# An encoder layer on eight cores: the products beside attention by 32 stationary columns, four side by side

**Profiler page.** The page is one execution under the profiler, slowest core; times in us unless marked ns, Lnnn a source line. Parts: engine busy times, 40 slices in busy tenths (PEclk is TensorE's granted clock), DMA queues, the critical chain, the costliest instruction groups (busy, mean ns, idle before and its releaser), DMA issues.

```text
span 1463.7 us, 24797 instructions; the slowest of 8 cores (1459.8 to 1463.7 us)
## 1 busy us (share of the span) xinstructions
PE 1257.5 (86%) x8207; PEld 485.9 (33%) x8207; DVE 684.8 (47%) x930; ACT 970.3 (66%) x1246; POOL 330.4 (23%) x333
## 2 busy tenths in 40 slices
PE   2799998656276778999998999999799999899995
PEld 1355553212021222333332333333233333344442
DVE  1578773798952323423227342332823412464226
ACT  4444556887998997776667777667778876343214
POOL 1455441212002204100225400122440001140014
PEclk9899999868599999999999999999999999999998
DMA  8624469999600060332221242422143242245441
GB/s 193 128 37 65 73 73 108 108 116 112 89 2 1 1 202 30 99 111 88 95 108 59 73 137 92 169 87 87 58 109 102 87 145 87 99 140 200 144 144 58
DMA packets 45192, 143.32 MB, mean 98 GB/s; under 512 B 13456, under 2 KB 22800, under 8 KB 34192
## 3 DMA queue, kind: packets, MB, share of 16 engines
q1 hardware_dynamic: 32480, 110.29, 22.5%
q0 software_dynamic: 12592, 31.46, 17.6%
HBM read 164.81 MB, written 29.36 MB: 133 GB/s over the span
## 4 chain that ended last, share of the span: by engine, by line
PE 69%; ACT 12%; DVE 8%; issue 7%; DMA 2%; POOL 2%; DVEq 0%; ACTq 0%; SPq 0%; POOLq 0%
PE ps L639 68%; ACT PT L954 6%; ACT lr L954 2%; DVE H L1257 1%; ACT L961 1%; ACT la L954 1%; DMA xT<-xT 1%; DVE dn L1484 1%; DMA tabS<-ropeS 1%; DVE HF L1436 1%; DVE gz L1257 1%; POOL ylq L453 1%; DVE y L1251 1%; POOL sqn L453 0%; POOL sumb L581 0%
## 5 line engine op out<-in xcount | busy, mean ns | idle before, releaser
L954 ACT ACTIVATE PT<-ps,misc 128x1024 bf16<-128x1024 f32 x512 | 536.8, 1123 | 106.8 <-PE ps L639 106.4
L639 PE MATMUL ps<-AT,ring 128*128 128x512 bf16 x1024 | 234.9, 382 | 0.0
L639 PE MATMUL ps<-QT,KT 64*128 64x512 bf16 x1024 | 173.7, 394 | 65.5 <-ACT PT L954 59.8
L639 PE MATMUL ps<-hb,ring 128*128 128x512 bf16 x960 | 224.3, 380 | 1.9 <-DVE gz L1251 1.0
L639 PE MATMUL ps<-PT,VX 128*32 128x512 bf16 x3072 | 219.9, 393 | 0.0
L1251 DVE TENSOR_TENSOR AT<-rl 128x512 bf16<-128x512 f32 x128 | 88.8, 695 | 201.0 <-ACT rl L954 200.3
L1251 DVE TENSOR_TENSOR gz<-ps,rr 128x512 f32<-128x512 f32 x64 | 44.2, 691 | 250.6 <-PE ps L639 248.0
L639 PEld LDWEIGHTS ps<-AT,ring 128*128 128x128 bf16 x1024 | 95.1, 98 | 134.9 <-issue 31.2
L954 ACT ACTIVATE rl<-ps 128x512 f32<-128x512 f32 x128 | 76.5, 597 | 91.3 <-PE ps L639 83.6
L639 PEld LDWEIGHTS ps<-hb,ring 128*128 128x128 bf16 x960 | 87.2, 98 | 130.2 <-issue 37.5
L453 POOL TENSOR_TENSOR ysq<-y 128x512 bf16<-128x512 f32 x16 | 19.2, 1200 | 437.8 <-DVE y L1251 437.8
(11 more groups left out here) (133 smaller groups left out, 1470.9 us busy)
## 6 DMA issues: line engine op xcount, KB each, us to landing
ring<-wbf SPq DMA_DIRECT2D x80, 1024.0 KB, 4.8
wbf<-wst POOLq DMA_DIRECT2D x20, 1024.0 KB, 103.1
H<-xT SPq DMA_DIRECT2D x4, 2048.0 KB, 12.4
xT<-xT POOLq DMA_DIRECT2D x7, 1024.0 KB, 9.5
out<-H SPq DMA_DIRECT2D x24, 256.0 KB, 7.7
wsq<-w_in SPq DMA_DIRECT2D x8, 384.0 KB, 8.8
wsf<-w_in SPq DMA_DIRECT2D x8, 256.0 KB, 9.2
wsg<-w_in SPq DMA_DIRECT2D x8, 256.0 KB, 8.6
```

What stands on the lines that cost most here:

```text
L639: return e.matmul(out, lhsT=lhsT, rhs=rhs, start=start, stop=stop)
L954: return e.activation(out=out, in_=in_, func=func, **kw)
```

**Starting point.**

| what | before |
|---|---|
| time, median of 3 runs | 1483.62 us (1466.15 to 1637.62) |
| profiled execution | 1465.27 us, span of its slowest core 1463.7 us |
| spans of the 8 cores | 1459.8 to 1463.7 us |
| mean granted TensorE clock, per core | 0.944 to 0.948 |
| PE busy | 1257.5 us (86%), 8207 products, as many weight loads |
| ACT busy | 970.3 us (66%) |
| DVE busy | 684.8 us (47%) |
| chain that ended last | PE 69%, ACT 12%, DVE 8% |
| one exp over two score banks, ACT | 1123 ns |
| one relu of a unit, ACT | 597 ns |

**Task.**

```
z = rms_norm(h) @ w_in                         # q (8 heads of 64), k, v (2 heads), xr, xg (512 each)
q, k = axial_rope(rms_norm(q)), axial_rope(rms_norm(k))
y_attn = softmax(q @ k.T * 64**-0.5) @ v       # no mask, 4096 keys
y_lru  = bidirectional_rglru(conv(xr)) * gelu(xg)
h = h + concat(rms_norm(y_attn), rms_norm(y_lru)) @ w_out      # 1024 x 1024
h = h + square(relu(rms_norm(h) @ w_up)) @ w_down              # 1024 x 4096 x 1024
h = h + sigmoid(rms_norm(h) @ w_ple_gate) * (p @ w_ple_proj)   # 1024 x 1024, 256 x 1024
return rms_norm(h)
```

**Change tried.** Units whose slot lies beside attention no longer issue one product with 128x128 weights into a whole PSUM bank. The new helper issues four with 128x32 weights, each with 32 of the 128 columns, the same moving data and 32 of the bank's 128 partitions. The units behind attention keep the full product. Order, waits, semaphores, banks and all other engines are unchanged.

```diff
--- before.py
+++ after.py
@@ -139,6 +139,7 @@
 FOURTH = [u_ for u_ in tail_units(3) if u_[0] != "gap"]
 N_DOWN = sum(1 for u_ in REST if u_[0] == "down")
 LAST = (REST[:4] + FOURTH[:1] + REST[4:N_DOWN] + FOURTH[1:5] + REST[N_DOWN:-1] + FOURTH[5:9] + REST[-1:] + FOURTH[9:])
+BESIDE = {u_ for s_ in SLOTS for u_ in s_}
 UNITS = [u_ for s_ in SLOTS for u_ in s_] + LAST
 
 
@@ -769,6 +770,14 @@
                 i_.then_inc(s_pv, 1)
 
 
+            def mu(u, w, lo, rhs, start, stop):
+
+                if u not in BESIDE:
+                    return mm(FB(u), w.c(lo, lo + 128), rhs, start, stop)
+                for h in range(4):
+                    i_ = mm(PS(BANK[USE[u]], 0, [[1, 512]], p0=32 * h, np_=32), w.c(lo + 32 * h, lo + 32 * h + 32), rhs, start, stop)
+                return i_
+
             def bank_free(k):
 
                 if USE_BEFORE[k] >= 0:
@@ -780,7 +789,7 @@
                 bank_free(USE[u])
                 e.wait_ge(s_ylq, tb + 1)
                 for cc in range(4):
-                    i_ = mm(FB(u), ones.full(), ylq[tb % 2].c(cc * 512, (cc + 1) * 512), cc == 0, cc == 3)
+                    i_ = mu(u, ones, 0, ylq[tb % 2].c(cc * 512, (cc + 1) * 512), cc == 0, cc == 3)
                 i_.then_inc(s_fp, 1)
 
             def assq(tb):
@@ -788,7 +797,7 @@
                 bank_free(USE[u])
                 e.wait_ge(s_ysq, 4 * tb + 4)
                 for g in range(4):
-                    i_ = mm(FB(u), ones.full(), ysq[g].full(), g == 0, g == 3)
+                    i_ = mu(u, ones, 0, ysq[g].full(), g == 0, g == 3)
                 i_.then_inc(s_fp, 1)
 
             def piece(tb, i):
@@ -806,9 +815,9 @@
                     e.wait_ge(s_yan, 4 * tb + 4)
                 o = (d % 4) * 1024
                 for cc in range(4):
-                    mm(FB(u), w.c(o + (4 + cc) * 128, o + (5 + cc) * 128), GX[cc].c(tb * 512, (tb + 1) * 512), cc == 0, False)
+                    mu(u, w, o + (4 + cc) * 128, GX[cc].c(tb * 512, (tb + 1) * 512), cc == 0, False)
                 for g in range(4):
-                    i_ = mm(FB(u), w.c(o + g * 128, o + (g + 1) * 128), yan[g].full(), False, g == 3)
+                    i_ = mu(u, w, o + g * 128, yan[g].full(), False, g == 3)
                 i_.then_inc(s_fp, 1)
 
             def hssq(tb, k):
@@ -816,11 +825,11 @@
                 bank_free(USE[u])
                 if added(tb, k):
                     e.wait_ge(s_hs[k], squares_until(tb, k))
-                    mm(FB(u), ones.full(), sum_b.full(), True, True).then_inc(s_fp, 1)
+                    mu(u, ones, 0, sum_b.full(), True, True).then_inc(s_fp, 1)
                     return
                 for d in range(8):
                     e.wait_ge(s_hs[k], squares_until(tb, k) - 7 + d)
-                    i_ = mm(FB(u), ones.full(), SQ_[tb].c(d * 512, (d + 1) * 512), d == 0, d == 7)
+                    i_ = mu(u, ones, 0, SQ_[tb].c(d * 512, (d + 1) * 512), d == 0, d == 7)
                 i_.then_inc(s_fp, 1)
 
             def up(tb, j):
@@ -831,7 +840,7 @@
                 for c in range(8):
                     if j == 0:
                         e.wait_ge(s_hb, 16 * tb + c + 1)
-                    i_ = mm(FB(u), w.c(o + c * 128, o + (c + 1) * 128), HB_[tb].c(c * 512, (c + 1) * 512), c == 0, c == 7)
+                    i_ = mu(u, w, o + c * 128, HB_[tb].c(c * 512, (c + 1) * 512), c == 0, c == 7)
                 i_.then_inc(s_fp, 1)
 
             def down(tb, d, part):
@@ -844,7 +853,7 @@
                 for j in range(8 * part, 8 * part + 8):
                     if d == 0:
                         e.wait_ge(s_at, 32 * tb + j + 1)
-                    i_ = mm(FB(u), w.c(j * 128, (j + 1) * 128), AT.c(j * 512, (j + 1) * 512), j == 0, j == 31)
+                    i_ = mu(u, w, j * 128, AT.c(j * 512, (j + 1) * 512), j == 0, j == 31)
                 if part == 3:
                     i_.then_inc(s_fp, 1)
 
@@ -866,7 +875,7 @@
                     e.wait_ge(d_pb, 16 * tb + 16)
                     e.wait_ge(d_wp, 16)
                 for c in range(2):
-                    i_ = mm(FB(u), WP.c(d * 256 + c * 128, d * 256 + (c + 1) * 128), pb.c(c * 512, (c + 1) * 512), c == 0, c == 1)
+                    i_ = mu(u, WP, d * 256 + c * 128, pb.c(c * 512, (c + 1) * 512), c == 0, c == 1)
                 i_.then_inc(s_fp, 1)
 
             todo = {"lssq": lssq, "assq": assq, "out": out, "hssq": hssq, "up": up,
```

**Estimate beforehand.** Beside attention TensorE was taken to set the pace. From a clean run of 1466 us, minus 22 for division changes, plus 7 for narrow groups, gave about 1451 us; predicted 1452 us, range 1436 to 1500.

**After the run.** Run time went down by 1.2%.

| | before | after |
|---|---|---|
| median of all runs | 1474.82 us | 1452.78 us |
| lowest run | 1464.72 us | 1447.43 us |
| ratio after / before | | 0.9879, 95% interval 0.9837 to 0.9921 |
| profiled execution, slowest core | 1463.7 us | 1461.6 us |
| profiled execution, core 3 | 1460.8 us | 1441.0 us |

The kernel is 1.1 to 1.2% faster, 16 to 18 us of 1466. In some executions of either kernel two cores or more are granted a lower clock and end late, and the medians and in part the ratio above mix these in; the runs that stand apart from them lie at 1464.7 to 1467.1 us before (median 1465.6) and at 1447.4 to 1454.1 us after (median 1449.3).

What follows compares the result with a forecast made beforehand.

Steps and rivals of the forecast that it cites:

- The price per change, read from starts: Beside attention, each change of the array's division costs 0.10 to 0.12 us; one fewer in 187 slots saves 22 us.
- The split: Unit stretches of sixteen (3.56 us) and eight products (1.83 us) read as 0.216 us each plus 0.10 us once.
- the upper end of its own reading: 0.12 us per change of division, from an estimated 0.10 to 0.12 us, used for 187 slots.
- The price of the narrow products: In units beside attention, up to 4 ns on each of 1859 groups of four, 0 to 7 us against the gain.
- The supply of instructions: Units beside attention need 11154 more TensorE instructions beside 16414; fetching them was named as what may go wrong.
- its strongest danger: At 32 ns per instruction a unit group takes 0.254 us, not 0.216: 70 us more, near 1515 us; slower overall 0.25.
- The rate read from the value stretch before: In attention's value stretch TensorE took 24 instructions in 0.76 us, 32 ns each, a possible limit for unit groups.
- 2.84 us of ScalarE work in a short slot: Two exps and one relu per slot, against 3.0 us a short slot would then have; little set for waits.

**Why the prediction was right.**

**The main cause.** Beside attention TensorE sets the pace, and each time it goes from one division of its array (how many rows and columns of weights one product takes) to another it loses 0.10 to 0.11 us. Before, a slot of attention had three divisions in turn: scores by 64 rows, values by 32 columns, units whole. The change gives the units the division of the value products and so takes away one change of three in 187 slots. 187 x 0.10 = 19 us; attention went from 853.8 to 835.2 us (median of the eight cores; 852.5 to 834.0 us on core 3), and the kernel from about 1466 to about 1449 us (ratio 0.9879, 0.9837 to 0.9921). The step is visible in one place of the timeline: from the start of the value products to the start of the unit it was 0.76 us and is 0.66 us; all other distances in the slot stayed (1.83 us for eight unit products, 0.53 to 0.54 us for the scores in most slots).

Three runs show that it is the change of division and not the narrow products. With one product in each slot made whole again at the unit's edge, and about nine in ten left narrow, the kernel took 1468.86 us, no better than before; with that one in the middle, which makes four changes in a slot, it took 1487.37 us. By the number of changes in a slot, two, three or four, attention took 835.2, 853.8 (856.2 with the whole product at the edge) and 874.6 us. With the units by 64 columns, narrow but not like their neighbour, it took 1465.92 us.

**The price per change, read from starts.** The prediction split stretches of eight and sixteen products into 0.216 us each and 0.10 us once, and took 0.12 us as the saving per slot, 22 us in all. Measured it is 0.10 us, and 18.5 us of attention on core 3. The split was right; the upper end of its own reading was too high.

**The price of the narrow products.** The prediction set up to 4 ns on each of 1859 groups, 7 us, against the gain. There was none per group: eight products' worth take 1.83 us either way, and with the units behind attention narrow too, 224 products there took 48.34 us against 48.35 us whole. So the sum, 1466 - 22 + 7 = 1451 us, has two terms that were too large and of opposite sign: 3.5 us too much gain, and 7 us of cost that did not come. They cancel in part, which helps the forecast of 1452 us to lie only 3 us above the 1449.3 us at which the kernel stands. That it falls on the median of all runs, 1452.78 us, is luck.

The Trainium skill, "TensorEngine Tiling (Array Packing)", under Tiling Modes, says that changing the tiling mode, and not only the tile, drains TensorE. The traces agree that such a change costs time, though they do not show the draining itself; they add the price, 0.10 to 0.11 us, and that going from 128x32 to 128x64 counts as a change. The Trainium skill's page "TensorE: Matmul & The Clock Gate", Part 3, adds some 4 ns per tile after the first to the span of a pack. In a back-to-back row no such cost is seen here: 224 groups of four follow each other at 0.216 us, as whole products do.

**The supply of instructions.** The prediction named as its strongest danger that TensorE takes instructions no faster than 32 ns each, which would have ended near 1515 us. That did not happen. In a unit stretch 64 instructions, loads and products, now pass in 1.83 us, 29 ns each, and with the units behind attention narrow too they passed there at 27 ns each for 48 us (1792 in 48.34 us), at the pace of whole products. The rate read from the value stretch before, 24 in 0.76 us, was not a limit: it was the time of three groups plus one change of division. What the change did bring is a few single gaps that no wait explains, at most 1.8 us in all on any core of the profiled execution; on four cores the longest stands before the same product. In the profile of the kernel that is narrow behind attention too they come to 0.9 to 4.4 us. The kernel before and the one with units by 64 columns, which adds a third as many instructions, have no such gap before a product in attention, other than some of 0.16 us on cores 0 and 6, whose traces lack records. The gaps look like a late supply of instructions, but no run was made to test that.

**ScalarE.** The prediction saw 2.84 us of ScalarE work in a short slot against 3.0 us, and so expected little of the gain to turn into waits. The waits of TensorE on the exponentials from 400 us to the end of attention are 49.5 us after and 49.0 before, on core 3.

**Why a profile page can hide it.** The slowest core of the profiled execution after, core 0, ends at 1461.6 us, 2 us before the old one. Its attention took from 418.7 to 1253.1 us, 834.4 us, as short as elsewhere; it began 20 us late. Core 1 is like it (418.1 to 1252.6 us). Windows view of 50 to 200 us after the change, core 1 and then core 3 (the first number in brackets counts TensorE's products, the third last number is the granted clock):

```profile
50.00:200.00 150.00, 146.34 (x713) 74.74 (x712) 95.30 (x165) 66.59 (x182) 66.60 (x77) 0.81 0.32 50
```

```profile
50.00:200.00 150.00, 141.27 (x828) 77.91 (x825) 114.77 (x205) 79.05 (x226) 73.81 (x85) 0.99 0.40 56
```

In the projection stage, which the change does not touch, core 1 was granted a clock of 0.81 of full speed on average over its two levels and core 3 0.99, and core 1 got through 713 products against 828. Core 0 had the same 0.81. What brings the lower clock there stays open; it is not an effect shown to belong to the change.

**What to carry to other kernels.**

Where TensorE sets the pace and small pieces of differently shaped products take turns, read the distance between starts for two lengths of the same piece: what does not scale is the price of changing the division. Giving neighbours the same division, even at four times the instructions, takes that price away; it pays once per change of division avoided, not per product, so long runs of one shape gain nothing. Adding the instructions was free per product at 27 to 29 ns each, but for single gaps of up to 1.8 us; both are worth measuring, on a long stretch and on every core, before relying on it. And read the gain on a core that started on time: the slowest core's span showed 2 us of it where attention had shortened by 19.

**What the runs showed of the hardware.**

- A change of the array's division costs 0.10 to 0.11 us between 128x32 and 128x128. Between 128x32 and 128x64 it costs as much (0.76 us from values to unit, and 0.66 us without a change). That between 128x128 and 64x128 was read from starts alone, also 0.10 us.
- Four products of 128x32 weights side by side, with the same 512 moving columns and four loads ahead of them, take what one of 128x128 takes, 0.216 us, for 896 in a row.
- With the units behind attention narrow too, TensorE took 1792 instructions in 48.34 us, loads and products together, without falling behind. In the 256 products' worth that followed it stopped once, before the same product on cores 3 and 7 (0.36 and 0.63 us idle).
- With narrow products, idle time of 0.39 to 1.77 us that no wait explains stands at one and the same place of the program on four cores, where the kernel before has none. Its cause is open.
